# Attention denominators from sums of two key blocks' weights, in the pairs 2 to 6 of the tiles 1 to 7

### What does this kernel compute?

```python
def chunked_rel_attention(x, w_qkv, rel_bias, w_o):
    ...  # 16 heads of 64; a chunk of 64 queries sees its own and the 8 chunks before it
        sc = jnp.einsum('bqhd,bkhd->bhqk', qc, kb).astype(jnp.float32) * scale + bias
        sc = jnp.where((key_pos >= 0)[None, None, None, :], sc, NEG_INF)
        pr = jax.nn.softmax(sc, axis=-1).astype(vb.dtype)
        return jnp.einsum('bhqk,bkhd->bqhd', pr, vb)
```

### What does the change do?

In the tiles 1 to 7 and the pairs 2 to 6, VectorE adds the weights of the units 0 and 1, and those of the units 2 and 3, into one of two new buffers, `Psum`. TensorE multiplies the two sums by the ones in place of the four units' weights; unit 4 is multiplied as before. The product with a sum is issued ahead of `weigh` of unit 2 or unit 4. ScalarE also waits for the sum before it writes a Pt buffer that the sum read. The sum is rounded to bf16.

```diff
@@ build
+    Psum = [alloc("Psum%d" % i, [2, T], BF16) for i in range(2)]
...
+    summed = lambda t, p: t > 0 and 2 <= p <= 6
+    twos = [(t, p, k) for t in range(NT) for p in range(8) if summed(t, p) for k in range(2)]
+    two_at = {u: n for n, u in enumerate(twos)}
...
+        ps_dve = C("ps_dve")
+        den_pe = C("den_pe")
@@ prog_pe
+            owed = []
+            def sum_ones(t, p, i):
+                m = two_at[t, p, i // 2]
+                if i == 1:
+                    b, u = B.take_at(("pd", t, p), 5)
+                    if u:
+                        pe.wait_ge(B.free[5], u)
+                pe.wait_ge(*ps_dve.at(m))
+                for hp in range(2):
+                    j = pe.matmul(ps[5][hp * 64:hp * 64 + 64, :], lhsT=ones64[:, :], rhs=Psum[m % 2][:, hp, :], start=i == 1,
+                                  stop=False, skip_group_check=True, tile_position=(0, hp * 64))
+                j.then_inc(*den_pe.up(m))
+
             def weigh(n):
...
+                if owed and i in (2, 4):
+                    sum_ones(*owed.pop())
                 if first:
-                    for nm, q in (("po", 4), ("pd", 5)):
+                    for nm, q in (("po", 4),) if summed(t, p) else (("po", 4), ("pd", 5)):
...
                 if last:
                     j.then_inc(B.full[4], 1)
+                if summed(t, p) and i < 4:
+                    j.then_inc(*pv_pe.up(n))
+                    if i in (1, 3):
+                        owed.append((t, p, i))
+                    return
@@ prog_act, attention
                         if n >= 4:
                             t4, p4, i4 = units[n - 4]
                             act.wait_ge(*(B.filled(("pd", t4, p4)) if i4 == lastu(t4) else pv_pe.at(n - 4)))
+                            if summed(t4, p4) and i4 < 4:
+                                act.wait_ge(*ps_dve.at(two_at[t4, p4, i4 // 2]))
@@ prog_dve, attention
                         dve.tensor_tensor(out=pt[:, :, q0:512], in0=pt[:, :, q0:512],
                                           in1=Bt[:, 2 * p:2 * p + 2, c0 + q0:c0 + 512], op=ALU.mult).then_inc(*pb_dve.up(n))
+                        if summed(t, p) and i in (1, 3):
+                            m = two_at[t, p, i // 2]
+                            if m >= 2:
+                                dve.wait_ge(*den_pe.at(m - 2))
+                            dve.wait_ge(*pb_dve.at(n))
+                            dve.tensor_tensor(out=Psum[m % 2][:, :, :], in0=Pt[(n - 1) % 4][:, :, :], in1=pt[:, :, :],
+                                              op=ALU.add).then_inc(*ps_dve.up(m))
```

### What does the profiler show before the change?

One profiled execution on the slowest core, in us unless ns is written; L12 is line 12 of the kernel. 1 busy time (PEld: TensorE's weight loads), 2 busy tenths in 40 slices (PEclk: granted clock), 3 DMA queues, 4 the chain that ended last, 5 costly groups with the idle time before them and its releaser, 6 DMA issues.

```text
span 3249.3 us, 58762 instructions; the slowest of 8 cores (3240.1 to 3249.3 us)
## 1 busy us (share of the span) xinstructions
PE 3190.2 (98%) x19216; PEld 1462.2 (45%) x19216; DVE 2109.5 (65%) x3367; ACT 1408.3 (43%) x2164; POOL 687.7 (21%) x774
## 2 busy tenths in 40 slices
PE   7999999999999999999999999999999999999998
PEld 3444444444444444444444444444444444444443
DVE  4778784855747557574466767678566476485675
ACT  4556542433324334243777676763233242242331
POOL 5665602112022120220000000001121220211202
PEclk9999999999999999999999999999999999999999
DMA  8899988779899997695455554459556355573551
GB/s 154 164 181 189 171 222 250 224 174 236 208 240 219 190 260 220 189 229 180 150 182 178 174 169 156 160 163 297 180 174 207 133 183 181 163 220 132 171 207 64
DMA packets 210375, 612.86 MB, mean 189 GB/s; under 512 B 112144, under 2 KB 112400, under 8 KB 167824
## 3 DMA queue, kind: packets, MB, share of 16 engines
q1 hardware_dynamic: 202608, 541.81, 53.1%
q0 software_dynamic: 7472, 67.29, 15.7%
HBM read 558.88 MB, written 138.94 MB: 215 GB/s over the span
## 4 chain that ended last, share of the span: by engine, by line
PE 89%; DVE 4%; issue 2%; DMA 2%; SPq 1%; ACT 1%; POOL 1%; DVEq 0%; POOLq 0%; ACTq 0%
PE psb L326 36%; PE psb L492 18%; PE psb L511 13%; PE psb L334 10%; PE psb L648 2%; PE psb L425 2%; PE psb L470 1%; PE psb L606 1%; PE psb L611 1%; PE psb L634 1%; PE psb L480 1%; SPq L1402 1%; DMA R<-res 1%; PE psb L378 1%; PE psb L640 1%
## 5 line engine op out<-in xcount | busy, mean ns | idle before, releaser
L326 PE MATMUL psb<-xb,ring 128*128 128x512 bf16 x6368 | 1380.4, 379 | 4.3 <-DMA ring<-wsrc 2.8
L326 PEld LDWEIGHTS psb<-xb,ring 128*128 128x128 bf16 x6368 | 622.6, 98 | 757.0 <-issue 7.5
L794 ACT ACTIVATE cb<-psb,zero,vec 128x512 f32<-128x512 f32 x352 | 273.1, 776 | 842.9 <-PE psb L326 840.5
L492 PE MATMUL psb<-ring,gbuf 128*128 128x512 bf16 x2640 | 572.2, 379 | 2.9 <-DVE ple L1070 2.9
L492 PEld LDWEIGHTS psb<-ring,gbuf 128*128 128x128 bf16 x2640 | 258.1, 98 | 315.1 <-issue 4.3
L900 DVE TENSOR_TENSOR R<-R,psb 128x512 f32<-128x512 f32 x128 | 83.2, 679 | 462.8 <-PE psb L492 445.4
L855 ACT ACTIVATE Pt<-psb,zero 128x1024 bf16<-128x1024 f32 (+3 forms) x312 | 329.4, 1077 | 101.0 <-PE psb L611 98.5
L1253 POOL TENSOR_TENSOR rs<-mv,epst 128x1 f32<-128x1 f32 x128 | 37.3, 292 | 1499.7 <-DVE mv L908 1499.7
L786 ACT ACTIVATE ge<-cb,vec 128x512 f32<-128x512 f32 x352 | 253.2, 719 | 228.1 <-DVE cb L1008 227.9
L1284 POOL TENSOR_TENSOR R<-R,alpha_t 128x1024 f32<-128x1024 f32 x64 | 149.5, 2357 | 763.8 <-DMA R<-res 763.8
L1005 DVE SCALAR_TENSOR_TENSOR cb<-psb,vec,cb 128x511 f32<-128x511 f32 x352 | 263.6, 749 | 48.4 <-ACT gh L798 15.3
(11 more groups left out here) (123 smaller groups left out, 3070.3 us busy)
## 6 DMA issues: line engine op xcount, KB each, us to landing
ring<-wc SPq DMA_DIRECT2D x304, 1024.0 KB, 7.0
res<-R SPq DMA_DIRECT2D x96, 512.0 KB, 8.0
R<-res SPq DMA_DIRECT2D x96, 512.0 KB, 11.4
wc<-wsrc POOLq DMA_DIRECT2D x44, 1024.0 KB, 15.2
zrow<-zn SPq DMA_DIRECT2D x96, 256.0 KB, 10.3
ring<-wc SPq DMA_DIRECT2D x32, 768.0 KB, 16.3
X<-xN SPq DMA_DIRECT2D x32, 512.0 KB, 13.6
out<-R SPq DMA_DIRECT2D x31, 512.0 KB, 3.5
```

Source lines behind the costliest of these rows:

```text
L326: i = pe.matmul(ps[b], lhsT=w[:, kc * 512 + col:kc * 512 + col + 128], rhs=src[:, kc, :], start=kc == 0, stop=kc == 7)
L492: i = pe.matmul(ps[bs[tb]], lhsT=gbuf[:, j, tb * 128:tb * 128 + 128], rhs=slot(L)[:, j8 * 512:j8 * 512 + 512], start=j == 0, stop=j == NFF ...
L794: act.activation(out=cb[j % 3][:, :], in_=ps[b], func=AF.Identity, bias=zero[:, :], scale=vcol(dw, 2 * NFF + j)).then_inc(*c_act.up((s, t, ...
```

### How fast was the old version?

| | |
|---|---|
| median of 3 runs | 3250.65 us (3249.86 to 3251.95) |
| profiled execution, span of the slowest core (its only time) | 3249.3 us; all cores 3240.1 to 3249.3 |
| PE busy | 3190.2 us (98%) |
| DVE busy | 2109.5 us (65%) |
| ACT busy | 1408.3 us (43%) |
| mean granted TensorE clock, by core | 0.997 to 0.999 |
| chain that ended last | PE 89%, DVE 4%, issue 2%, DMA 2% |
| products with the ones, L648 | 624, between 1513.0 and 2174.0 us |

### What happened to the run time?

New time over old: 0.9971, so close to no change.

The changed kernel takes 3241.83 us (median of eight executions; the kernel before 3251.48 us beside it). Some executions of every kernel ran with half of the cores at a lower granted clock; they are in these two medians, without them the medians are 3241.17 and 3250.65 us, and the ratios are taken without them. The ratio is 0.9971 with a 95% interval of 0.9959 to 0.9984: a gain of about 9.6 us or 0.3%, and by the interval 5 to 13 us. The forecast was 3236.5 us, and the time lies just above its range of 3234 to 3241 us; the gain is two thirds of the forecast 14 us.

What follows compares the result with a forecast made beforehand. TensorE was taken to bound the attention stage: 70 sets x 0.21 = 14.7 us removed, about 0.5 us given back, 14 us net, so 3250.65 - 14 is about 3236.5 us. The range was 3234 to 3241 us.

Steps and rivals of the forecast that it cites:

- TensorE bounds the attention, and a removed set is worth its 0.21 us: Attention stage: TensorE is busy 566.45 of 570 us; the next product starts 0.21 us behind a set of two ones products.
- The 0.5 us set aside for short products next to weight loads: TensorE in the attention: about 0.5 us given back, an estimate, as 128-column products now stand closer to weight loads.
- All 70 sets lie on the path: Seven tiles of five pairs make 35 pairs and 70 sets removed from TensorE: 70 x 0.21 = 14.7 us.
- Additions fall into idle gaps of VectorE: VectorE's 70 additions fall into an idle 0.89 us or the wait for the reciprocal; 1.38 us more per pair fit.
- in pair 6 the sum pushes the residual addition by about 0.6 us, and TensorE doesn't see it: VectorE's residual addition starts about 0.6 us later; TensorE still has eight key products to do before needing that bank.
- The busy share: VectorE's busy time per 11 us window: 6.19 in a light pair, 8.30 in pair 6, where 9.7 still fit.
- TensorE doesn't wait for the sums themselves: The sums are read one step later, after a further batch of projections, so TensorE shouldn't wait for them.
- The milder case: Pair 6 alone loses up to 0.7 us seven times, and the gain falls to about 9 us.
- the prediction's worst case: Each sum delays the weights TensorE reads next by 0.69 us: 34 us more, 3284 us; slower by over 0.2% had 0.03.

### Why was the prediction partly wrong?

The forecast was a gain of 14 us, and 9.6 us came (3251.48 to 3241.83 us). The direction was right, and so was what a removed product is worth. Wrong was that VectorE's additions would cost TensorE nothing: at two places they give back 3.8 us of the attention stage. The stage, from its first to its last exponential, took 664.7 us before the change and 654.3 us with it; a kernel that drops the same number of products and adds nothing takes 650.5 us. A set below is the two products with the ones, one for each head, that one unit or one sum needs. The residual addition is VectorE's addition of an output projection to the residual, which frees the bank that TensorE wants next.

- **TensorE bounds the attention, and a removed set is worth its 0.21 us: right.** A pair of heads without layer norm steps on VectorE went from 10.84 to 10.41 us, that is 0.43 us for two sets, and ten sets of a tile (the mean of the tiles 2 to 6) gave 87.17 - 84.96 = 2.2 us where nothing was added. The 0.5 us set aside for short products next to weight loads are shown by no run: these 2.2 us are no less than 10 x 0.21.
- **All 70 sets lie on the path: wrong for the last tile.** The pairs 4 to 6 of tile 7 have fewer projections beside them, and TensorE already waited for VectorE in the pairs 5 and 6 before the change (0.19, 0.65 and 0.64 us). With the products dropped and nothing added, tile 7 gained 0.87 us (80.86 to 79.99), all of it in its pairs 2 and 3: the pairs 4, 5 and 6 kept their 9.5, 9.5 and 8.8 us. The other three pairs' 1.3 us were never to be had. The sum multiplied a slope read in the middle of the stage by all 35 pairs.
- **Additions fall into idle gaps of VectorE: right for the pairs without layer norm steps, wrong at the end of tile 7.** All 70 additions made alone, with TensorE's work as before, left the time at a ratio of 1.0005 and the tiles 2 to 6 at 87.14 us. In tile 7 VectorE works without a gap in pair 6, and the weights that TensorE reads next come later: one of its waits went from 0.63 us without additions to 1.31 us with them. The additions cost that tile 1.2 us (79.99 to 81.20): 0.3 us in pair 5, by the first exponentials (9.50 to 9.82 us), and the rest behind pair 6, where the way from the first to the last exponential of pair 7 went from 6.54 to 7.6 us. With sums in its pairs 2 and 3 only, it took 80.05 us. So tile 7 gained nothing from the change; it lost 0.34 us against before.
- **The step that failed most: in pair 6 the sum pushes the residual addition by about 0.6 us, and TensorE doesn't see it.** Against TensorE it was pushed by 1.44 us. Before, it started 0.06 us ahead of the key products of the next pair (1908.14 against 1908.20), with the products dropped and no addition 0.37 us behind them, with the additions alone 0.74 us behind, and with the whole change 1.38 us behind (1902.24 against 1900.86). So TensorE's own gain is 0.43 us of the push and the addition 0.80 us and not 0.6, as it starts 0.79 us behind the multiply whose result it needs, where other instructions start 0.6 us behind the one ahead. The other 0.2 us are about one set: the changed kernel issues the second sum's set behind the key products, and so reaches them that much sooner (read from the order of issue, not tested by itself). The bank is needed 1.74 us behind the start of the key products and the addition takes 0.68 us, so about 1.06 us of lateness should be free, an estimate; 0.74 and 0.78 us were free, 1.38 us was not. TensorE loses 0.47 us there in each of the tiles 1 to 6, which is all that the pair had gained: 10.87 us against 10.84. It is a matter of order, not of work: with the residual addition one 0.69 us instruction earlier, and everything else as in the change, the tiles 2 to 6 went from 85.44 to 85.08 us.
- **The busy share was the wrong witness.** That 9.7 of 11 us still fit in pair 6 was true, and VectorE did 9.24 us in such a window. A share says that the work fits in the period, not that the one result that TensorE waits for comes in time.
- **TensorE doesn't wait for the sums themselves: right.** On the core traced, no wait of TensorE ends with a sum.

The account of the stage in us: 70 x 0.215 = 15.1 removed, of which the kernel without additions gained 14.2; about 2.5 given back in the tiles 1 to 6 and 1.2 in tile 7; that leaves 10.5, and 10.4 were measured. The 2.5 are lengths of tiles, 0.4 to 0.7 us in each of the tiles 2 to 6 (mean 0.48) and 0.1 in tile 1. The six waits of 0.47 us make 2.8 us, so about 0.3 us came back elsewhere, which these runs don't place. With both places mended, the residual addition moved and tile 7 using sums in its pairs 2 and 3 only, the stage is 650.9 us and the kernel takes 3236.61 us. That this equals the forecast 3236.5 us is in part luck: the kernel before took 3249.51 us beside it, and the gain by the ratio of 0.9963 is 12 us, not 14.

The milder case named in the prediction, pair 6 losing up to 0.7 us seven times for a gain of about 9 us, has nearly the right total. It was right for six of the seven, at 0.47 us each; the rest is the last tile, where it was another delay, that of the weights. That delay was the prediction's worst case, 34 us for all 70 sums; it came at the end of the last tile alone.

The Trainium skill, "Perfetto Trace Analysis", section "Optimization Strategy", says that a kernel can have several regimes among which the most-contended engine changes. The trace agrees for the last tile: from 2150 to 2155 us VectorE is busy 4.79 of 5 us and TensorE 3.15. In pair 6 of the other tiles TensorE stays the busier one (10.77 against 9.24 of 11 us) and loses time to one late result of VectorE all the same.

### What carries over to other kernels?

When work moves from the bounding engine to one with slack, don't ask whether it fits in the idle share: list the results that the bounding engine waits for, with the distance between each one and its need, and take into account that the distance shrinks by what the bounding engine gains as well as by what is added ahead of it. Multiply a gain read in the steady state only by the repetitions in which the engine really is full; first and last tiles have other neighbours. Where the added instruction makes a needed one late, try first to let the needed one go ahead: here one swap of two instructions brought back 0.36 of the 0.48 us a tile that the additions cost (85.44 to 85.08 us, against 84.96 us without any addition).

### What did the runs show of the hardware?

The addition of two bf16 tiles of 1024 columns takes 692 ns on VectorE, about as long as the bf16 multiply of the same shape (688 ns). The Trainium skill, "VectorE: DVE Perf Modes", section "The perf-mode tier table (the rule you actually need)", caps such a two-operand operation at two elements a cycle. The same page of the Trainium skill, section "The TRN2 errata — SBUF-src ops pay a fixed extra latency per instruction", gives a fixed term of about 150 cycles, measured on a copy, and a clock of 0.96 GHz. (150 + 512) / 0.96 GHz = 690 ns is an estimate from that page, and the trace agrees.

An instruction of VectorE that needs the result of the one just ahead starts later than one that doesn't: the sum 0.79 us behind its multiply (1898.44 to 1899.23), the next, independent instruction 0.61 us behind the sum (to 1899.84).

TensorE's granted clock fell to its lower level (1.2 of 2.4 GHz) for a part of the time in tile 7, on seven of the eight cores of the changed kernel in its profiled execution, and on none before. Ahead of it stood idle times of 0.98 and 1.31 us close together in TensorE's timeline. In the changed kernel, core 6, with the columns of the busy times above (the clock is the number behind POOL); it is 0.70 and 0.73 in two stretches of 3 us:

```profile
2150.00:2155.00 5.00, 3.15 (x30) 1.33 (x26) 4.79 (x7) 3.55 (x4) 0.00 (x0) 1.00 0.31 125
2155.00:2158.00 3.00, 2.04 (x14) 0.80 (x16) 2.79 (x6) 2.26 (x4) 0.00 (x0) 0.70 0.63 248
2158.00:2161.00 3.00, 3.00 (x24) 1.44 (x22) 3.00 (x6) 2.48 (x3) 1.31 (x2) 0.73 0.04 14
```

The seven cores with the fall have a tile 7 of 81.14 to 81.24 us and the one without it 81.13 us, so it cost at most 0.1 us there. In the kernel with the products dropped one core had such a fall in tile 7, and its tile took 80.24 us against 79.95 to 79.97 us on the others. A fall at the start of the attention cost more: in both kernels the cores that had it there (two of eight before, six of eight after) show a stage longer by 1.7 us (666.4 against 664.7 us, 656.1 against 654.4 us). One of the two cores before, core 0, with the granted clock at 0.72 behind a window in which TensorE was busy 4.16 of 6 us:

```profile
1496.00:1502.00 6.00, 4.16 (x40) 1.84 (x36) 3.78 (x6) 4.82 (x6) 0.69 (x2) 1.00 0.00 0
1502.00:1508.00 6.00, 5.96 (x40) 3.06 (x42) 2.28 (x4) 1.86 (x3) 0.00 (x0) 0.72 0.35 134
```

Cores 0 and 6 of the changed kernel had the same idle time (busy 4.12 of 6 us from 1508 to 1514 us) without a fall in that stretch. Which cores get it isn't explained by these runs, nor whether it is a part of why the whole kernel gained less than the stage; the stage lengths compared above are those of cores without it at the start.
